# Bias rows as three bf16 parts in one matmul, window attention in quarter tiles, two more ring pairs

### What is the reference?

```python
def second_block(...):
    for i in range(DEPTH_2):
        ...
        x = layer_norm(DEEPNORM_ALPHA * x + mix, mix_ln_g[i], mix_ln_b[i])
        x = layer_norm(DEEPNORM_ALPHA * x + squared_relu_mlp(x, mlp_w_up[i], mlp_w_down[i]), ...)
        x = x + jax.nn.sigmoid(x @ ple_w_gate[i] + ple_b_gate[i]) * (p[i] @ ple_w_proj[i])

def shared_kv(x, pos, kv_w, kv_b):
    kv = x @ kv_w + kv_b
    ...

def swa_sink_attention(x, pos, k_sh, v_sh, w_q, b_q, sinks, w_o, b_o):
    q = partial_rope((x @ w_q + b_q).reshape(B, S, A_Q_HEADS, A_HEAD_DIM), pos)
    ...
    m = jnp.maximum(jnp.max(scores, axis=-1), sink)
    e = jnp.exp(scores - m[..., None])
    probs = e / (jnp.sum(e, axis=-1) + jnp.exp(sink - m))[..., None]
    out = jnp.einsum('bnkgqs,bnskd->bnqkgd', probs.astype(x.dtype), vb).reshape(B, S, D_MODEL)
    return out @ w_o + b_o
```

### What was edited?

The bias rows are loaded once in float32, split on VectorE into three bf16 rows, and copied into place with six small transfers; each bias matmul then contracts three bf16 rows with ones. Window attention works on two groups of heads, each of both key row groups; scores and weighing alternate between tiles of TensorE, and the turned probabilities are copied as whole banks. The residual of the own tokens goes in alternating column halves. The ring gets two more pairs, and some semaphores of the first norm are merged.

```diff
-SCORE3_BANKS = (0, 1, 3, 4)
+SCORE3_BANKS = ((0, 1), (3, 4))
+TURNED3_BANKS = ((5, 6), (0, 7))
...
-BIAS_ROWS = (0, 32, 64)
+BIAS_PARTS = 3
+BIAS_COLUMNS = {"gate0": 0, "q3": D, "out3": 2 * D, "gate1": 3 * D, "kv3": 4 * D}
+BIAS_BLOCKS = (4 * D + T) // P
...
     handed_over = len(free_at) * [True]
     uses, places = [0] * len(free_at), []
...
-        MIX = sb("MIX", [P, 2, T])
+        ROOM = sb("ROOM", [P, 5, T])
+        MIX, MEAN, SQ = ROOM[:, 0:2, :], ROOM[:, 2, :], ROOM[:, 3:5, :]
...
-            PT_BACK, PT_OWN = sb("PT_BACK", [P, 2, 2, 4, OWN], F32, sub), sb("PT_OWN", [P, 2, 2, 4, OWN], F32, sub)
+            PT_BACK, PT_OWN = sb("PT_BACK", [P, 2, 2, 2, 2, OWN], F32, sub), sb("PT_OWN", [P, 2, 2, 2, 2, OWN], F32, sub)
...
+        bias_at = STAGE_CONSTANTS + 2 * D
+        BIAS_RAW = CONST[0:BIAS_BLOCKS, bias_at:bias_at + P]
+        BIAS_SPLIT = CONST[0:BIAS_BLOCKS, bias_at + P:bias_at + 3 * P].bitcast(BF16).rearrange("r (n c) -> r n c", c=P)
+
+        def bias_rows_of(name):
+
+            return slice(32, 32 + BIAS_PARTS) if name == "kv3" else slice(0, BIAS_PARTS)
+
+        def bias_row(name, first, columns):
+
+            at = BIAS_COLUMNS[name] % (4 * D) + first
+            return BIAS[bias_rows_of(name), at:at + columns]
         RING = [RING_OWN[:, i, :] for i in range(OWN_PAIRS)] + [W_raw.rearrange("p n d -> p (n d)")]
         RING += [RING_LATE[:, i, :] for i in range(LATE_PAIRS)] + [RING_LAST[:, i, :] for i in range(LAST_PAIRS)]
         RING += [MIXED.rearrange("p k t -> p (k t)")] + [RING_MORE[:, i, :] for i in range(MORE_PAIRS)]
...
 
+        def head_pairs(g):
+
+            return [4 * r + 2 * g + j for r in range(2) for j in range(2)]
+
         def scores3(i):
 
-            return PS[:, SCORE3_BANKS[i // 2], i % 2 * SEEN:(i % 2 + 1) * SEEN]
+            bank = SCORE3_BANKS[i % 4 // 2][i // 4]
+            return PS[:, bank, i % 2 * SEEN:(i % 2 + 1) * SEEN]
+
+        def weighed3_sums(u):
+
+            return PS[:, 3 + u, 0:2 * P]
 
         def own_tile(k):
...
+                if slot == len(RING) - 1 and handed_over:
+                    sp.wait_ge(embedded, 3)
+                elif free_at and handed_over:
                     sp.wait_ge(back_used, len([n for n in SPLIT if n < free_at]))
                 elif free_at:
...
+                for k in (0, 4, 1, 5, 2, 6, 3, 7):
                     tokens = x_t(k)
...
 
-            def bias_own(name, row, at):
-
-                r, rows = ROUNDS[name], slice(BIAS_ROWS[row], BIAS_ROWS[row] + 1)
+            def bias_own(name):
+
+                r = ROUNDS[name]
                 free_own(r)
                 for h in range(2):
-                    pe.matmul(PS[h * OWN:(h + 1) * OWN, r.banks[2], :], const("one", OWN, rows),
-                              BIAS[rows, at + h * T:at + (h + 1) * T], start=True, stop=False, skip_group_check=True)
-
-            def bias_back(name, row, at):
-
-                r, rows = ROUNDS[name], slice(BIAS_ROWS[row], BIAS_ROWS[row] + 1)
+                    pe.matmul(PS[h * OWN:(h + 1) * OWN, r.banks[2], :], ONE_B[bias_rows_of(name), 0:OWN],
+                              bias_row(name, h * T, T), start=True, stop=False, skip_group_check=True)
+
+            def bias_back(name):
+
+                r = ROUNDS[name]
                 free_back(r)
                 for h in range(2):
-                    pe.matmul(PS[:, r.banks[h], :], const("one", P, rows), BIAS[rows, at + h * T:at + (h + 1) * T],
-                              start=True, stop=False, skip_group_check=True)
+                    pe.matmul(PS[:, r.banks[h], :], ONE_B[bias_rows_of(name), :], bias_row(name, h * T, T), start=True,
...
-                            pe.matmul(PS[:, r.banks[h], out], const("one", P, row), BIAS[row, D + out.start:D + out.stop],
+                            pe.matmul(PS[:, r.banks[h], out], ONE_B[parts, :], bias_row("kv3", h * 2 * P, 2 * P),
                                       start=False, stop=False, skip_group_check=True)
...
-                for i in range(Q_HEADS // 2):
-                    r, c = divmod(i, 4)
-                    rows = slice(r * HD, r * HD + HD)
-                    if i // 2 == 2:
+                for g in range(2):
+                    if g:
                         pe.wait_ge(*own_taken("kv3"))
                         pe.wait_ge(*back_taken("kv3"))
-                    for u in range(2):
-                        mm = pe.matmul(PS[u * OWN:(u + 1) * OWN, SCORE3_BANKS[i // 2], i % 2 * SEEN:(i % 2 + 1) * SEEN],
-                                       QT[rows, c, u * OWN:(u + 1) * OWN], KT[rows, u, :], start=i % 2 == 0, stop=False,
-                                       skip_group_check=True)
-                    mm = pe.matmul(PS[:, SCORE3_BANKS[i // 2], i % 2 * SEEN:(i % 2 + 1) * SEEN], IDENT_B[:], WINDOW_MASK_B[:],
-                                   start=False, stop=True, skip_group_check=True)
-                    if i % 4 == 3:
-                        mm.then_inc(scored3, 1)
-                bias_own("out3", 2, 0)
+                    for j in range(2):
+                        for r in range(2):
+                            rows, scores = slice(r * HD, r * HD + HD), scores3(4 * r + 2 * g + j)
+                            for u in range(2):
+                                part = slice(u * OWN, (u + 1) * OWN)
+                                pe.matmul(scores[part, :], QT[rows, 2 * g + j, part], KT[rows, u, :], start=j == 0, stop=False,
+                                          skip_group_check=True)
+                    for i in head_pairs(g):
+                        mm = pe.matmul(scores3(i), IDENT_B[:], WINDOW_MASK_B[:], start=False, stop=True, skip_group_check=True)
+                    mm.then_inc(scored3, 1)
+                bias_own("out3")
                 own_residual(ROUNDS["out3"], own_tokens)
-                for r in range(2):
-                    pe.wait_ge(shared3, r + 1)
-                    for c in range(4):
-                        pe.transpose(PS[:, 5 - r, c * P:c * P + P], S3[:, 4 * r + c, 0:P], const("ident"))
-                    for c in range(4):
-                        mm = pe.transpose(PS[0:OWN, 6 + r, c * P:c * P + P], S3[:, 4 * r + c, P:SEEN], const("ident"))
+                for g in range(2):
+                    back_bank, own_bank = TURNED3_BANKS[g]
+                    pe.wait_ge(shared3, g + 1)
+                    for n, i in enumerate(head_pairs(g)):
+                        pe.transpose(PS[:, back_bank, n * P:n * P + P], S3[:, i, 0:P], const("ident"))
+                    for n, i in enumerate(head_pairs(g)):
+                        mm = pe.transpose(PS[0:OWN, own_bank, n * P:n * P + P], S3[:, i, P:SEEN], const("ident"))
                     mm.then_inc(probs_turned, 1)
-                for r in range(2):
-                    pe.wait_ge(probs_own, 2 + r)
-                    if r:
-                        pe.wait_ge(probs_back, 1)
-                    for u in range(2):
-                        out, v = PS[r * HD:r * HD + HD, u, 0:4 * OWN], slice((2 * u + r) * HD, (2 * u + r + 1) * HD)
-                        pe.matmul(out, KV_BACK[:, v], PT_BACK[:, r, u].rearrange("p c q -> p (c q)"), start=True,
-                                  stop=False, skip_group_check=True)
-                        mm = pe.matmul(out, KV_OWN[0:OWN, v], PT_OWN[0:OWN, r, u].rearrange("p c q -> p (c q)"), start=False,
-                                       stop=True, skip_group_check=True)
-                        if r:
-                            mm.then_inc(weighed3, 1)
+                pe.wait_ge(probs_back, 2)
+                pe.wait_ge(probs_own, 2)
+                for u in range(2):
+                    for values, probs, first in ((KV_BACK, PT_BACK, True), (KV_OWN[0:OWN], PT_OWN[0:OWN], False)):
+                        for r in range(2):
+                            v = slice((2 * u + r) * HD, (2 * u + r + 1) * HD)
+                            mm = pe.matmul(weighed3_sums(u)[r * HD:r * HD + HD, :], values[:, v], probs[:, :, r, :, u, :],
+                                           start=first, stop=not first, skip_group_check=True)
+                    mm.then_inc(weighed3, 1)
                 own_blocks("out3", whole("out3"), lambda k: MT[:, k, :], lambda k: pe.wait_ge(mt_ready, k // 4 + 1), opened=True)
...
                 act.activation(KV_BACK[:, 0:2 * P], back_sums("kv3", 0)[:, 0:2 * P], ACT.Copy).then_inc(taken, 1)
-                for r in range(2):
-                    act.wait_ge(maxed3, r + 1)
-                    for i in range(4 * r, 4 * r + 4):
...
-                    act.activation(SOFT[:, 3, 4 * r:4 * r + 4], SOFT[:, 3, 4 * r:4 * r + 4], ACT.Exp).then_inc(sinks_in, 1)
-                for r in range(2):
-                    act.wait_ge(probs_turned, r + 1)
-                    if r == 0:
-                        act.activation(PT_BACK[:, r].rearrange("p u c q -> p c u q"),
```

(113 more changed lines are left out.)

56 lines of the change are left out of this document (24 added, 32 removed).

### What does the profiler show before the change?

The page is one execution under the profiler, slowest core; times in us unless marked ns, Lnnn a source line. Parts: engine busy times, 40 slices in busy tenths (PEclk is TensorE's granted clock), DMA queues, the critical chain, the costliest instruction groups (busy, mean ns, idle before and its releaser), DMA issues.

```text
span 755.7 us, 9442 instructions; the slowest of 8 cores (749.3 to 755.7 us)
## 1 busy us (share of the span) xinstructions
PE 730.6 (97%) x3701; PEld 501.6 (66%) x3701; DVE 363.5 (48%) x511; ACT 299.7 (40%) x563; POOL 236.9 (31%) x194
## 2 busy tenths in 40 slices
PE   7999999999999999999989999999999999989996
PEld 5888888766877887878976666666666465533332
DVE  4484787156467216910125787664555672320002
ACT  4123252266589005122213576764555662301101
POOL 3886567510324675886760000000000000000000
PEclk8999999999999999999999999999999999899999
DMA  8442222310011222332388775554666858699993
GB/s 256 160 136 84 93 103 85 105 37 2 29 56 56 91 84 83 113 117 107 111 251 286 245 245 219 206 205 176 222 226 227 281 210 281 198 339 317 346 348 136
DMA packets 24418, 129.84 MB, mean 172 GB/s; under 512 B 3971, under 2 KB 4659, under 8 KB 12979
## 3 DMA queue, kind: packets, MB, share of 16 engines
q1 hardware_dynamic: 23552, 127.00, 48.8%
q10 hardware_dynamic: 822, 2.23, 1.0%
HBM read 128.91 MB, written 0.26 MB: 171 GB/s over the span
## 4 chain that ended last, share of the span: by engine, by line
PE 89%; ACT 3%; POOL 2%; DVE 2%; DMA 2%; issue 1%; SPq 0%; DVEq 0%; POOLq 0%
PE PS L1286 20%; PE PS L1271 15%; PE PS L829 5%; PE PS L830 5%; PE PS L831 5%; PE PS L869 3%; PE PS L871 3%; PE PS L870 3%; PE PS L957 2%; PE PS L955 1%; PE PS L956 1%; PE PS L1007 1%; PE PS L992 1%; POOL W_lo L715 1%; DMA X<-in_x 1%; PE PS L1030 1%
## 5 line engine op out<-in xcount | busy, mean ns | idle before, releaser
L715 POOL TENSOR_TENSOR W_lo<-W_raw,W_hi 128x1024 fp32r<-128x1024 f32 x61 | 153.5, 2516 | 5.1
L829 PE MATMUL PS<-A,W_hi 128*128 128x512 f32 x184 | 72.0, 391 | 1.4 <-POOL W_lo L715 1.3
L831 PE MATMUL PS<-A,W_hi 128*128 128x512 f32 x184 | 71.6, 389 | 0.0
L830 PE MATMUL PS<-A,W_lo 128*128 128x512 f32 x184 | 71.6, 389 | 0.0
L713 POOL TENSOR_SCALAR W_hi<-W_raw 128x1024 fp32r<-128x1024 f32 x61 | 63.8, 1045 | 0.0
L712 POOL TENSOR_TENSOR HOLD<-HOLD 1x1 f32<-1x1 f32 x61 | 14.7, 241 | 151.9 <-PE PS L1078 63.5
L2620 DVE TENSOR_TENSOR WB_lo<-RING_OWN,WB_hi 128x1024 fp32r<-128x1024 f32 x42 | 50.8, 1223 | 17.6 <-ACT WB_hi L1959 15.6
L1959 ACT ACTIVATE WB_hi<-RING_OWN 128x1024 fp32r<-128x1024 f32 x42 | 43.8, 1043 | 0.0
L829 PEld LDWEIGHTS PS<-A,W_hi 128*128 128x128 f32 x184 | 34.5, 188 | 10.3 <-issue 2.3
L831 PEld LDWEIGHTS PS<-A,W_hi 128*128 128x128 f32 x184 | 34.5, 188 | 7.2
L830 PEld LDWEIGHTS PS<-A,W_lo 128*128 128x128 f32 x184 | 34.6, 188 | 7.0
(11 more groups left out here) (443 smaller groups left out, 1518.7 us busy)
## 6 DMA issues: line engine op xcount, KB each, us to landing
RING_OWN<-in_wide_weights SPq DMA_DIRECT2D x38, 1024.0 KB, 7.0
W_raw<-in_weights SPq DMA_DIRECT2D x61, 512.0 KB, 3.3
RING_LATE<-in_wide_weights SPq DMA_DIRECT2D x21, 1024.0 KB, 8.6
RING_LAST<-in_wide_weights SPq DMA_DIRECT2D x10, 1024.0 KB, 17.0
W_raw<-in_wide_weights SPq DMA_DIRECT2D x7, 1024.0 KB, 6.7
MIXED<-in_wide_weights SPq DMA_DIRECT2D x6, 1024.0 KB, 7.3
RING_MORE<-in_wide_weights SPq DMA_DIRECT2D x6, 1024.0 KB, 15.3
X<-in_x SPq DMA_DIRECT2D x4, 512.0 KB, 9.3
```

The lines of the kernel that those rows point to most:

```text
L715: pool.tensor_tensor(W_lo[:, s, :], W_raw[:, r, :], W_hi[:, s, :].bitcast(F32), ALU.subtract).then_inc(w_lo, 1)
L829: pe.matmul(PS[:, bank, :], W_hi[:, slot, w], hi[:, kk, :], start=first, stop=False)
L830: pe.matmul(PS[:, bank, :], W_lo[:, slot, w], hi[:, kk, :], start=False, stop=False)
L831: done = pe.matmul(PS[:, bank, :], W_hi[:, slot, w], lo[:, kk, :], start=False, stop=last)
```

### What were the times without the change?

| what | before |
|---|---|
| median of 3 runs | 769.65 us (769.19 to 772.21) |
| profiled execution, its own time | 757.51 us |
| its span, slowest core | 755.7 us (749.3 to 755.7 over the cores) |
| TensorE matmul busy | 730.6 us, 97% |
| TensorE weight load busy | 501.6 us |
| VectorE, ScalarE, GpSimd busy | 363.5, 299.7, 236.9 us |
| bytes moved | 129.84 MB, mean 172 GB/s |
| chain that ended last | PE 89%, ACT 3%, POOL 2%, DVE 2%, DMA 2% |

### What was predicted before the run?

TensorE was taken to bound the kernel from the first embedding's gate to the end. The terms 4.2 + 1 + 2 - 0.4 = 6.8 us led from 769.65 to 762.8 us, 8 in 10 between 757.5 and 768.

### Did it help?

Faster: a run takes 1.1% less time than it did.

The changed kernel takes 759.7 us in the median of 20 runs, the kernel before 769.04 us in 20 runs beside it. The ratio is 0.9885, with a 95% interval of 0.9855 to 0.9916: 1.15% faster, or 8.8 us (the medians lie 9.3 us apart). In some executions of either kernel cores of one die ended late under a lower granted clock, which the ratio leaves out and the medians do not, and the profiled execution of the changed kernel is one of them (cores 4 and 5, clock 0.969).

What follows compares the result with a forecast made beforehand.

Steps and rivals of the forecast that it cites:

- TensorE bounds this end of the kernel: From the first embedding's gate to the end, time taken off TensorE counts one for one while weights stay ahead.
- The bias rows bring 4.2 us: Fourteen float32 bias matmuls cost 9.9 us; bf16 halves their records, saving 4.9 us, of which 4.2 us counts.
- the share of the attention output's bias: Half of the attention output's bias, roughly 0.7 us of the bias saving, may fall in the wait for the softmax.
- The weighing's new order brings 1 us: In the attention's weighing, 4.6 us for eight matmuls, neighbours in different column halves show little overlap: 1 us saved.
- Scores, softmax and residual bring 2 us: Scores whose neighbours alternate rows too, softmax started sooner and the residual in alternating order: 2 us saved, an estimate.
- Waiting for all four copies costs 0.4 us back: In the attention, waiting for all four copies of the turned probabilities loses 0.4 us.
- Two more ring pairs keep the weights from setting the end: 2 MB more held, about 6 us of delivery; nothing off TensorE, but queues ending near 742 us don't set the end.
- The feared longer stay at the lower clock: Burstier attention keeps TensorE at its lower clock longer: 5 us lost against 3 gained, about 772 us; slower by over 0.5%: 0.08.

### Why the time came out so

The main cause is the bias rows. With them put back alone as single float32 rows the changed kernel went from a ratio of 0.9885 to 0.9944, 4.5 us of the 8.8. With the masks put back between the scores it went to 0.9907 against 0.9884, 1.7 us; with the old order of neighbours in scores and weighing to 0.9911, 2.0 us. Together that is 0.0108 of 0.0115, but the intervals of the last two overlap that of the changed kernel (0.9855 to 0.9916), so the sum is no proof that nothing else counts.

The traces agree. From the first own projection to the end of the program, the mean over the cores was 164.2 us before and 154.9 and 155.0 in two executions of the changed kernel (the first without its two cores at the lower clock of 0.81); with float32 bias rows it was 160.3, with the old order 158.2, with the masks between 157.2, and without the two ring pairs 154.9.

The forecast was 6.8 us, and 8.8 came. That it fell so close is in part luck: the weighing was put too low, the price of the copies too low as well, and the bias rows came out near their size for a wrong reason.

Point by point:

- TensorE bounds this end of the kernel, and time taken off it counts: true. In the changed kernel the weight queues are quiet from 728 us on core 2, while the last product ends near 738. With float32 bias rows put back, a core without any stay at the lower clock takes 4.0 us more from the first own projection to the first score (53.7 against 49.7) and 0.5 us more in the last gate, and the kernel is 4.5 us slower.
- The bias rows bring 4.2 us, because bf16 takes half the records of float32 at the same cost of a record: the size came out close, by a reason that was wrong. The two 512-column back matmuls of the first gate went from 1.91 to 0.53 us, about a quarter, since each of the two float32 records of a matmul takes 0.48 us and the one bf16 record 0.26; the own pairs went from 1.0 to 0.33. Of the 6.5 us of busy time that went, 4.5 lay on the path; the share of the attention output's bias fell into the wait for the softmax, as forecast, but it was not 0.7 us: that bias took 1.0 us at the full clock and 1.9 at half, and takes 0.33. A spell (a few us at the lower clock) behind the old back bias was not in the forecast: 0.89 of the clock from 600 to 616 us on 6 of 8 cores, now 1.00, worth 1.5 us on a core that has it.
- The weighing's new order brings 1 us: mis-sized by its reading of the rows. It was held that products alternating between column halves show little overlap, because eight 512-column records, that is four matmuls, took 1.94 us. They overlap fully: two float32 matmuls of 512 columns in 64-column halves take 0.86 us, while one of 128 columns takes 0.95. So the weighing fell from 4.6 to 2.3 us where the clock was full. On five of eight cores the clock was at its half level there, and of the 2.3 us 0.4 was left.
- Scores, softmax and residual bring 2 us: about right in size, while the cause named for the scores failed. With the copies' price in it, the stretch from the first score to the weighing went from 11.2 to 9.8 us on cores at the full clock, and from 12.6 to 10.1 in the mean. The alternation of key rows brought nothing (2.49 against 2.53 us without it). It was the masks, moved behind the scores, that took the scores from 5.29 to 2.49 us; put back between them, they brought the 5.29 us back. Alternating the residual's halves saved 0.5 us in the last down product (3.18 to 2.69 us for its first two blocks with the residual).
- Waiting for all four copies costs 0.4 us back: too small. Transposes and copies went from 2.3 to 3.0 us to 3.7 to 4.4 (at the full clock from 3.00 to 3.67, 0.7 us), as both the second softmax group and the slowest copy are now waited for before any weighing.
- Two more ring pairs keep the weights from setting the end: half true. With them taken out, the weight queues went quiet only near 736 us on core 2, and three of eight cores waited 0.5 to 1.1 us in the last gate. But the kernel wasn't slower (ratio 0.9857, 0.9841 to 0.9874), so no gain from them is shown.
- The feared longer stay at the lower clock came in the attention, but not in the whole. Weighing and output product lost 4 us to it on five of eight cores (0.51 from 648 to 658 us on core 2). From the first own projection to the last matmul, though, the granted clock puts TensorE at its lower level for 15.0 us before, in the mean of the cores, and for 11.9 and 11.1 us in the two executions of the changed kernel (again without the two cores at 0.81). With idle matmuls filling the waits, all eight cores kept the full clock there, and the time stayed (0.9877): the fillers overran by 3.1 us, and the low spell moved into the MLP.

### What carries over to other kernels?

Count a bias or any thin matmul by passes and columns, not by rows: here three bf16 rows in one matmul cost a quarter to a third of one float32 row. Group matmuls by their shape in the array, and set neighbours of one shape into different column halves; a product of another shape between them costs more than its own time. Before crediting a shorter stretch, look at the granted clock behind it on every core: part of what was saved may be paid as a spell at half the clock.

### What did the runs show of the hardware?

- Sixteen score records, that is eight matmuls (64x64, 192 columns, float32), took 0.81 us in one piece, and four took 0.48 us when a 128x128 bf16 product stood between them. With all masks between, a head pair with its mask took 0.66 us, in groups 0.31. Twelve changes of shape fewer saved 2.8 us, at most 0.23 us for each, as a part is overlap that was lost. An estimate from the 0.66 us of a float32 matmul of 384 columns: one of 192 takes 0.33, so the eight matmuls of a group, if only two ran at a time, would need 1.3 us. They took 0.81, and about the same when neighbours did not alternate key rows, so more than two overlapped; over two groups that accounts for at least 1.0 of the 2.8 us and leaves at most 0.15 us for a change.
- Two float32 matmuls of 256 columns in the two column halves took 0.58 us at the full clock and 1.05 at half; one alone between others of another shape took 0.57 and 1.04.
- A float32 matmul of 384 columns over 128x128 took 0.66 us and shows as two records. "FP8 and Floating Point Precision" of the Trainium skill, TensorE Precision Notes, says that true float32 is four passes through the array. An estimate from that figure, four times 384 columns at 2.4 GHz, is 0.64 us, so the trace agrees.
- The clock fell behind 1.9 us of one-row float32 matmuls in which the records show TensorE busy without a gap: 0.50 from 608 to 610 us. Behind 0.53 us of three-row bf16 ones it never did there, on 48 cores of six executions. Type, rows and length changed together.
- Spells at half the clock are not the same on all cores of one execution. In the changed kernel five of eight cores had one in the weighing, in its repetition two, and the nine cores without one there all had one that began between 659 and 667 us, around the start of the MLP.
